# Three of a depthwise convolution's 31 taps as diagonal matmuls on TensorE

**Trace summary.** How to read it: one execution, slowest core, us unless ns; L and a number is a source line. 1 busy time by engine, 2 the same in 40 slices (tenths; PEclk the granted TensorE clock), 3 DMA queues, 4 the chain that set the end, 5 groups by cost and what they waited for, 6 DMA issues and landing times. The chain is left out here.

```text
span 1790.5 us, 18579 instructions
## 1 busy us (share of the span) xinstructions
PE 1633.6 (91%) x6851; PEld 1200.6 (67%) x6851; DVE 871.8 (49%) x1222; ACT 609.7 (34%) x885; POOL 365.8 (20%) x469
## 2 busy tenths in 40 slices
PE   4899999998999998799999999999899999988377
PEld 3788888886778422235688888888477776766255
DVE  4777246334554223464443434432544344699844
ACT  3422222223342221343343212222441323666442
POOL 2011000000000000002000778520001100799700
PEclk9899999999999887599999999999999999999689
DMA  9687434232323100002233333373033132222101
GB/s 347 213 265 264 135 119 152 94 98 63 95 71 84 46 1 23 0 1 50 63 95 102 110 118 118 100 230 113 12 109 103 47 86 59 83 82 81 37 24 47
DMA packets 202194, 176.33 MB, mean 98 GB/s; under 512 B 6907, under 2 KB 181319, under 8 KB 201606
## 3 DMA queue, kind: packets, MB, share of 16 engines
q1 hardware_dynamic: 186902, 121.87, 23.0%
q0 software_dynamic: 14064, 51.34, 8.2%
q10 hardware_dynamic: 1152, 2.10, 0.3%
HBM read 166.90 MB, written 8.39 MB: 98 GB/s over the span
## 5 line engine op out<-in xcount | busy, mean ns | idle before, releaser
L1651 PE MATMUL ps<-h_hi,w_hi 128*128 128x512 f32 x1224 | 489.9, 400 | 36.4 <-DVE h_lo L1117 24.3
L1653 PE MATMUL ps<-h_hi,w_lo 128*128 128x512 f32 x1224 | 480.4, 392 | 0.0
L1652 PE MATMUL ps<-h_lo,w_hi 128*128 128x512 f32 x1224 | 480.2, 392 | 0.0
L1077 DVE TENSOR_TENSOR w_lo<-w_stage,w_hi 128x1024 fp32r<-128x1024 f32 x225 | 298.0, 1337 | 313.7 <-ACT w_hi L714 311.5
L714 ACT ACTIVATE w_hi<-w_stage 128x1024 fp32r<-128x1024 f32 x225 | 231.0, 1048 | 197.7 <-PE ps L1653 188.4
L1651 PEld LDWEIGHTS ps<-h_hi,w_hi 128*128 128x128 f32 x1224 | 232.2, 190 | 97.8 <-issue 48.2
L1652 PEld LDWEIGHTS ps<-h_lo,w_hi 128*128 128x128 f32 x1224 | 232.4, 190 | 49.0 <-issue 2.4
L1653 PEld LDWEIGHTS ps<-h_hi,w_lo 128*128 128x128 f32 x1224 | 232.0, 190 | 49.5
L1651 PE MATMUL ps<-a_hi,w_hi 128*128 128x512 f32 x544 | 225.4, 414 | 19.2 <-DVE a_lo L1589 12.8
L1652 PE MATMUL ps<-a_lo,w_hi 128*128 128x512 f32 x544 | 214.6, 394 | 0.0
L1653 PE MATMUL ps<-a_hi,w_lo 128*128 128x512 f32 x544 | 214.4, 394 | 0.0
(11 more groups left out here) (364 smaller groups left out, 1595.3 us busy)
## 6 DMA issues: line engine op xcount, KB each, us to landing
w_stage<-in_w_gu SPq DMA_DIRECT2D x88, 512.0 KB, 4.1
ada_w<-in_w_ada POOLq DMA_DIRECT2D x72, 512.0 KB, 5.9
w_stage<-in_w_down SPq DMA_DIRECT2D x44, 512.0 KB, 3.8
w_stage<-in_w_in SPq DMA_DIRECT2D x24, 512.0 KB, 3.9
w_stage<-in_odd_w_in SPq DMA_DIRECT2D x24, 512.0 KB, 3.8
w_stage<-in_even_w_in SPq DMA_DIRECT2D x16, 512.0 KB, 4.0
w_stage<-in_w_out SPq DMA_DIRECT2D x8, 512.0 KB, 4.0
mats<-mats_d POOLq DMA_DIRECT2D x4, 1024.0 KB, 8.3
```

Of the source, the lines that this page charges most:

```text
L1077: dve.tensor_tensor(w_lo[:, c % RING], w_in[:, c % RING], w_hi[:, c % RING].bitcast(F32), ALU.subtract).then_inc(w_split, 1)
L1651: pe.matmul(bank, w_hi[:, slot, k], rhs_hi, start=start, stop=False, skip_group_check=True)
L1652: pe.matmul(bank, w_hi[:, slot, k], rhs_lo, start=False, stop=False, skip_group_check=True)
L1653: return pe.matmul(bank, w_lo[:, slot, k], rhs_hi, start=False, stop=stop, skip_group_check=True)
```

**Timings so far.**

| | us |
|---|---|
| three runs | 1798.14, 1797.42, 1792.2 |
| median | 1797.42 |
| profiled execution, its time | 1792.65 |
| profiled execution, its span | 1790.5 |
| PE busy | 1633.6 |
| DVE busy | 871.8 |
| ACT busy | 609.7 |
| POOL busy | 365.8 |

**Reference program.**

```python
def _odd_mixer(h, w_in, conv_w, conv_b, ln_g, ln_b, w_out):
    proj = jnp.einsum('bsd,de->bse', h, w_in)
    val, gt, z = ...                       # 1024 channels each
    g = val * jax.nn.sigmoid(gt)
    c = lax.conv_general_dilated(g, kern, window_strides=(1,), padding=[(30, 0)],
                                 feature_group_count=1024)   # 31 taps for each channel
    c = c + conv_b
    mu = jnp.mean(c, axis=-1, keepdims=True)
    cc = c - mu
    var = jnp.mean(cc * cc, axis=-1, keepdims=True)
    c = cc * lax.rsqrt(var + LN_EPS) * ln_g + ln_b
    y = jax.nn.silu(c) * jax.nn.silu(z)
    return jnp.einsum('bse,ed->bsd', y, w_out)
```

**Modification.** Taps 0 to 2 become matmuls of the tile with three diagonal matrices, summed in PSUM bank 7. ScalarE builds the diagonals (identity times the tap's column of weights), two sets in turn, and copies the bank with the bias into POOL's sum. POOL keeps 13 taps (now 3 to 15), VectorE keeps 15 (16 to 30) where it had 17. On ScalarE the copy that starts POOL's sum stands behind the tile's first four products, where the first tap stood ahead of them.

```diff
--- before.py
+++ after.py
@@ -66,6 +66,7 @@
 GLU_TILES = [0, 2, 1, 3]
 TAPS = 31
 POOL_TAPS = 13
+PE_TAPS = 3
 
 
 MH, AH, DH = 4, 8, 64
@@ -300,6 +301,7 @@
         cw = put("cw", [P, KT, TAPS])
         tap_of = [tmp2[:, 0], tmp2[:, 1], sq[:, 0], sq[:, 1]]
         cw_rows = put("cw_rows", [TAPS, D])
+        dgc = put("dgc", [P, 2, PE_TAPS, P])
         ln_eps = put("ln_eps", [P, 1])
 
         put = region(arena, nc.sbuf_usable_end - arena)
@@ -365,7 +367,7 @@
                                                          sem("glu_read"), sem("gp_ready"))
         cw_in, cw_t, cw_ready, odd_zero = sem("cw_in"), sem("cw_t"), sem("cw_ready"), sem("odd_zero")
         tap_ready, g_ready, odd_read, pool_tap = sem("tap_ready"), sem("g_ready"), sem("odd_read"), sem("pool_tap")
-        tap_prod = sem("tap_prod")
+        tap_prod, dgc_ready, pe_tap = sem("tap_prod"), sem("dgc_ready"), sem("pe_tap")
         cv_ready, tap_done, mean_sum, cc_ready = sem("cv_ready"), sem("tap_done"), sem("mean_sum"), sem("cc_ready")
         out_done = sem("out_done")
         cq_ready, var_sum, lr_ready = sem("cq_ready"), sem("var_sum"), sem("lr_ready")
@@ -991,10 +993,13 @@
                         act.activation(tmp[:, t % 2], ps[n % 4][:], ACT.Tanh, scale=0.5).then_inc(odd_read, 1)
                     if n % 3 == 2:
                         act.activation(zo[:, t], ps[n % 4][:], ACT.Silu).then_inc(odd_read, 1)
-                        first_tap(t)
                     for k in range(*[(4, 9), (9, POOL_TAPS), (0, 4)][n % 3]):
                         if n >= 2:
                             tap(n // 3 - (n % 3 < 2), k)
+                    if n % 3 == 1:
+                        diagonals(t)
+                    if n % 3 == 2:
+                        first_taps(t)
                 for k in range(4, POOL_TAPS):
                     tap(KT - 1, k)
                 act.wait_ge(pool_tap, KT * POOL_TAPS)
@@ -1023,15 +1028,25 @@
             def tap(t, k):
 
                 m = t * POOL_TAPS + k
+                act.wait_ge(g_ready, t + 1)
                 upto(act, pool_tap, m - 3)
-                act.activation(tap_of[m % 4], gb[:, t % 2, 1 + k:1 + k + S], ACT.Copy, scale=cw[:, t, 1 + k:2 + k]) \
+                act.activation(tap_of[m % 4], gb[:, t % 2, PE_TAPS + k:PE_TAPS + k + S], ACT.Copy,
+                               scale=cw[:, t, PE_TAPS + k:PE_TAPS + k + 1]) \
                     .then_inc(tap_prod, 1)
 
-            def first_tap(t):
-
-                act.wait_ge(g_ready, t + 1)
+            def diagonals(t):
+
+                act.wait_ge(cw_ready, 1)
+                upto(act, pe_tap, t - 1)
+                for k in range(PE_TAPS):
+                    ins = act.activation(dgc[:, t % 2, k], ident[:], ACT.Copy, scale=cw[:, t, k:k + 1])
+                ins.then_inc(dgc_ready, 1)
+
+            def first_taps(t):
+
+                act.wait_ge(pe_tap, t + 1)
                 upto(act, cv_ready, t - 1)
-                act.activation(pacc[:, t % 2], gb[:, t % 2, 0:S], ACT.Identity, scale=cw[:, t, 0:1],
+                act.activation(pacc[:, t % 2], ps[7][:], ACT.Identity,
                                bias=cols[:, CONV_B + t:CONV_B + t + 1]).then_inc(tap_ready, 1)
 
             norm_rs(2)
@@ -1529,7 +1544,7 @@
                                   0.5, None, ALU.mult).then_inc(cw_ready, 1)
                 dve.wait_ge(cw_ready, 1)
                 dve.wait_ge(odd_zero, 1)
-                first = 1 + POOL_TAPS
+                first = PE_TAPS + POOL_TAPS
                 left = TAPS - first
 
                 def taps(t, begin, end):
@@ -1565,6 +1580,7 @@
                         dve.wait_ge(odd_read, 2 * t + 1)
                         upto(dve, tap_done, (t - 1) * left)
                         upto(dve, tap_prod, (t - 1) * POOL_TAPS)
+                        upto(dve, pe_tap, t - 1)
                         dve.scalar_tensor_tensor(gb[:, t % 2, TAPS - 1:], tmp[:, t % 2], 1.0, ps[n % 4][:],
                                                  ALU.add, ALU.mult).then_inc(g_ready, 1)
                     if t:
@@ -2017,6 +2033,15 @@
                     pe.wait_ge(cv_ready, t + 1)
                     pe.matmul(ps[6][:], ones[:], cv[:, t], start=(t == 0), stop=(t == KT - 1)).then_inc(mean_sum, 1)
 
+                def taps(t):
+                    pe.wait_ge(g_ready, t + 1)
+                    pe.wait_ge(dgc_ready, t + 1)
+                    upto(pe, tap_ready, t)
+                    for k in range(PE_TAPS):
+                        mm = pe.matmul(ps[7][:], dgc[:, t % 2, k], gb[:, t % 2, k:k + S],
+                                       start=(k == 0), stop=(k == PE_TAPS - 1))
+                    mm.then_inc(pe_tap, 1)
+
                 pe.wait_ge(cw_in, 16)
                 for t in range(KT):
                     mm = pe.transpose(ps[5][:, t * 32:t * 32 + TAPS], cw_rows[:, t * P:(t + 1) * P],
@@ -2030,6 +2055,8 @@
                     upto(pe, g_ready, (n - 4 + 2) // 3)
                     if n >= 2:
                         project(0, T_ODD + n, n % 4)
+                    if n % 3 == 2:
+                        taps(n // 3)
                     if n % 3 == 2 and n > 6:
                         mean(n // 3 - 2)
                 mean(KT - 2)
```

**Predicted.** The prediction took POOL's 13 additions per tile to bound the convolution. Boundary waits of 8.8 us and a first tile some 1.6 us later summed to about 10.5 us more; it forecast 1807 us, range 1800 to 1815.

**Outcome.** About level: a run takes 0.42% more time than it did.

| | median us | runs |
|---|---|---|
| before | 1794.72 | 20 |
| after | 1804.31 | 20 |

The ratio is 1.0042 with a 95% interval of 1.0024 to 1.0061: slower by 7.5 us, between 4.3 and 10.9 us. The profiled execution after took 1806.75 us with a span of 1804.7 us; one run after, of 1947.7 us, stands apart: its mean granted TensorE clock is 0.814 where the other nineteen have 0.943 to 0.955, and the ratio leaves it out.

The account below looks back on a forecast made before the run.

Parts of the forecast that it names:

- POOL's 13 additions per tile set the pace: In the convolution, POOL's additions run back to back with 0.08 us between them, while VectorE waits 3.31 us at the end.
- the two taps taken from VectorE: Per convolution tile, 1.5 us of work leaves VectorE, which already waits for POOL; nothing was credited.
- POOL would stand idle at each tile boundary: POOL waits while ScalarE makes one product and copies the bank out; seven boundaries make 8.8 us.
- The sum: Seven boundaries in the convolution, 8.8 us, plus the first tile's later start, some 1.6 us: about 10.5 us.
- 1.25 us for a boundary: At a tile boundary: hand-over 0.04 us, product 0.72 and copy 0.57 make 1.33 us, less the usual 0.08.
- the copy of the matmuls' sum out of its PSUM bank: On ScalarE at each tile boundary, a copy out of PSUM was taken as 0.57 us.
- The later start of the first tile: At the convolution's beginning, the first tile starts later by about three products more, some 1.6 us.
- The forecast time: Whole kernel: 1807 us, range 1800 to 1815; faster 5%, the same 13%, slower 82%.
- TensorE's new work: Diagonal matmuls on TensorE, about three of 0.86 us, 2.6 us per tile, were taken to fit into its idle time.
- The way to the other side: Fewer POOL-VectorE collisions, costing 1.8 us per tile, return 12 us over eight tiles: near 1796 us, not slower; same 13%.

**Why the prediction was right.**

**In short.** The change made the program slower because POOL, which sets the pace of the convolution, now stands idle for 1.47 us at each of seven tile boundaries, until ScalarE's copy begins the next tile's sum. That adds 1.40 us to each of seven periods, 9.8 us of the 11.4 us by which the convolution is longer in the trace. The prediction named this wait and its cause ahead of the result. The convolution is here the time from ScalarE's first copy of z to VectorE's last merge.

**What bounds the convolution.** The prediction said that POOL's 13 additions per tile set the pace and that the two taps taken from VectorE are worth nothing. That was right. POOL has no wait between its first addition and its last before. With two of VectorE's taps left out of the kernel before and nothing else changed, the time stayed (ratio 1.0012, interval 0.9987 to 1.0036) and the convolution took 162.79 us for 162.84; VectorE merely waited 5.28 us instead of 3.31 us for POOL's last addition.

**The main cause.** The prediction said that POOL would stand idle at each tile boundary, since ScalarE's copy that begins a tile's sum now stands behind that tile's first four products, and the fourth product needs a buffer that POOL's last addition of the tile before still reads. The trace after has just this: seven waits of POOL, each 1.47 us, each ended by ScalarE's copy. In one of them POOL's last addition ends at 1580.26 us, the fourth product starts at 1580.35, the copy at 1580.98, and POOL at 1581.73. Two runs show it to be the cause of the slowdown. The kernel before with nothing but that order changed was slower by 0.76% (0.46% to 1.07%), its convolution 11.7 us longer; the changed kernel with the old order put back was within the noise of the kernel before (ratio 1.0019, 0.9991 to 1.0046), its convolution only 2.5 us longer.

**The sum.** The prediction counted 1.25 us for a boundary (one product and one copy with a short hand-over, less POOL's usual gap); 1.40 us were measured (a period of 21.87 us after, 20.47 before). The main term that was mis-sized is the copy of the matmuls' sum out of its PSUM bank: it was priced by z's copy of 0.57 us, which adds no bias, and takes 0.67 us. The hand-over to ScalarE took 0.09 us where 0.04 was counted, and that back to POOL, 0.08 us, was left out. Against that, the whole product, 0.72 us, was counted where ScalarE starts its next instruction after 0.63, so a part of the errors cancelled. Seven boundaries make 9.8 us, not 8.8. The later start of the first tile, put at 1.6 us, was 1.64 us. That is close by luck: the prediction called it three products more, which by its own 0.72 us are 2.2 us, and gave no working. In the trace POOL starts 3.20 us behind ScalarE's first instruction for the tile (four products in 2.45 us, the copy 0.67, a hand-over 0.08), and before it started 1.56 us behind it (the first tap 0.71 us, one product 0.72, a hand-over 0.13). By the trace the convolution is 11.4 us longer, the sum said 10.5.

**The forecast time.** The timed runs say 7.5 us (4.3 to 10.9), so the profile's 11.4 us lies just above what the timing allows. No run here shows where the difference goes. The scatter of whole runs is larger than it: the nineteen runs after go from 1793.8 us at a mean granted clock of 0.954 to 1811.9 us at 0.944. The forecast of 1807 us stood on the median of the first three runs before, 1797.42 us, and so meant 9.6 us more; the medians of the twenty runs each are 9.6 us apart as well, with both 2.7 us lower. That the two agree so well is luck, given this scatter.

**TensorE's new work.** The prediction took the three matmuls per tile, 2.6 us, to fit into TensorE's idle time. Between 1550 and 1690 us they took 2.81 us in four tiles and 4.28 to 4.51 us in the other three, where TensorE had stood idle for 1.85 to 2.72 us until the diagonals were there. They fit as far as the end is concerned: with the old order on ScalarE and the matmuls in place POOL had no wait at a boundary. They weren't free, though. ScalarE waited 17.4 us for gate projections between 1550 and 1690 us, where before it waited for none, and none of that shows in POOL's waits, which are 1.47 us at every boundary. With the old order and the diagonals built earlier, TensorE was busy for 99.35 us of the 100 from 1550 to 1650 us, for 89.24 before: the idle time that the prediction counted on is all but used up.

**The way to the other side.** The prediction named collisions between POOL and VectorE: were they to become rarer with a lighter VectorE, up to 12 us might come back. They did not. POOL's additions took 152.6 us after and 152.2 us before, 104 in each, and 152.2 us too with two taps left out of the kernel before. The trace shows what they collide with: in the last tile after, pairs of POOL's additions took 2.61 us beside VectorE's taps, while a pair took 3.5 to 3.6 us where a split of weights fell on it. The taps that left read one tile from SBUF (beside their column of weights) and one from PSUM; the splits, three per tile, read two from SBUF, and they stayed. The Trainium skill, SBUF — State Buffer, in its section on SBUF's two separate sides, says that VectorE and GpSimd share a pair of ports as an exclusive lock, and that a VectorE instruction with two SBUF inputs contends for it with a GpSimd instruction that reads SBUF; whichever starts first keeps it to its end. The trace agrees, with 2.61 us for a pair beside the taps and 0.9 to 1.0 us more beside a split.

**What to carry to other kernels.**

Before moving work off an engine, find the engine that has no gaps in that stage: here POOL had 0.08 us between additions while VectorE, as busy by its busy time (46.97 of 50 us, POOL 47.33), waited for it at the end. When an instruction that feeds the pacing engine moves in another engine's program, look at what it now stands behind: an instruction that waits for the pacing engine's last result turns a prepared input into an idle gap at every round. An ordering loss can be told from the cost of the new work by making the reorder alone in the old kernel and by undoing it alone in the new one.

**What the runs showed of the hardware that was not expected.**

**TensorE fell to its lower clock while it had more work.** TensorE's timeline after, the diagonal matmuls of two neighbouring tiles (six instructions for three matmuls), and the stretch from 1575 us (length in us, busy us of PE, PEld, DVE, ACT and POOL, granted clock, DMA share, GB/s):

```profile
1575.67 4.28 PE L2041 MATMUL ps<-gb,dgc 128*128 128x512 f32 x6 [2.72 <-issue]
...
1597.56 2.81 PE L2041 MATMUL ps<-gb,dgc 128*128 128x512 f32 x6 [0.39 <-issue]
```

```profile
1575.00:1580.00 5.00, 4.33 (x7) 2.06 (x8) 3.72 (x6) 3.94 (x7) 4.76 (x4) 0.66 0.18 52
```

In the first of these two tiles TensorE had just sat idle for 2.72 us, because the diagonals were built late on ScalarE (they end at 1575.57), and the granted clock in these 5 us is 0.66 of the full 2.4 GHz, so it stood at the lower level of 1.2 GHz for a part of them; the same six instructions took 4.28 us where they took 2.81 us behind an idle time of 0.39 us. Two more tiles show it, with 4.51 us each behind 1.85 and 1.86 us of idle time (granted clock 0.70 from 1620 to 1625 us and 0.76 from 1665 to 1670); four tiles with 0.58 us or less ahead took 2.81 us. Before, the granted clock was 1.00 in the two stretches of 50 us from 1550 to 1650 us. Here it cost nothing: these matmuls end at 1579.95 us, and the copy that reads their sum stands behind the fourth product, which starts at 1580.35.

**A collision can lengthen POOL's side alone.** VectorE's and POOL's timelines after, a split of weights and the pair of additions beside it, then 13 taps of the last tile and a pair beside them:

```profile
1554.66 1.23 DVE L1092 TENSOR_TENSOR w_lo<-w_stage,w_hi 128x1024 fp32r<-128x1024 f32 x1 [1.29 <-ACT w_hi L716]
...
1553.43 3.60 POOL L700 TENSOR_TENSOR pacc<-pacc,sq 128x512 f32<-128x512 f32 x2
...
1693.33 8.65 DVE L1561 SCALAR_TENSOR_TENSOR ps<-gb,cw,ps 128x512 f32<-128x512 f32 x13
...
1695.12 2.61 POOL L700 TENSOR_TENSOR pacc<-pacc,sq 128x512 f32<-128x512 f32 x2
```

The split took 1.23 us, as it does where POOL is idle (after the convolution, at 1713.03 us before), and the pair of additions beside it 3.60 us, 1.0 us over the 2.61 us of the pair beside the taps. The mean split fell from 2.02 to 1.56 us between 1550 and 1690 us, and POOL gained nothing by it.
